# FFN products interleaved by group, gated-convolution units ahead of the x/B units, and a ring of 31 weight slots

## The chip, the cores and the metric

The kernel runs on the 8 cores of one Trainium2 chip, as one program per core. The metric is the device time in microseconds of the slowest core. The span of a core is the time from its first to its last instruction.

## The reference

Two transformer-like blocks run over 256 tokens of width 1024 in float32.

- Block one: RMS norm, one input product, three mixers side by side (a gated spatial unit, a causal attention with forget gates, a cross attention to 256 memory tokens), an output product, and a feed-forward part, `f = square(relu(h @ w_ff1)) @ w_ff2` with 4096 hidden columns, normed and added to the stream.
- Block two: 16 meta tokens go in front (272 rows). After an RMS norm one product gives `z` (1024), `xBC` (2048), `dt` (16) and the two halves `a`, `g` of a gated convolution (1024 each):

```
xbc = silu(causal_depthwise_conv(xbc, 4 taps));  xs, B, C = split(xbc)
y_ssd  = scan over state with dt, A;  y_ssd = norm((y + D*xs) * silu(z))
y_conf = silu(layernorm(causal_depthwise_conv(a * sigmoid(g), 31 taps)))
h = h + [y_ssd, y_conf] @ w_out
h = h + peer_ffn(norm(h));  return norm(h)
```

`peer_ffn` scores 8 heads against two sets of 128 keys, takes the best 16 of each pair, gathers the chosen rows of `w_down` and `w_up` (16384 experts of width 1024) and mixes them.

## The kernel before

Every core computes block one for all 256 tokens, and so it does the x and B columns of block two ("xb units"), which a scan needs for all earlier tokens. From there on each core works for its 32 own tokens: the gated convolution, `C` and `z` need only these tokens and 30 before them (a window of 62, padded to 64 or 96 columns), and then come the output product, the queries, the key scores, and 64 gathers of 128 expert rows (32 of `w_down`, 32 of `w_up`, 512 KB each).

Weights come in units of 128 x 1024 floats (512 KB). A **stream unit** (105 of them, `STREAM`) lands in one of four `raw` slots; ScalarE rounds it to its high part (`hi_to`, line 973), VectorE subtracts to get the low part (`lo_to`, line 1344; for the units in `POOL_LOW` GpSimd does it, line 1909), both into one of three slots `W`; TensorE then makes three products for each tile (`three`, lines 429 to 431; the first units of a stage in `first_pair`). `hi_to` of unit u waits until unit u-3 has been multiplied (`s["unit"]`). The low part of unit u frees its `raw` slot, and SyncE's queue, which is in order, then loads unit u+4. An **own unit** (62 of them, `w_own`) is used as it lands, in plain float32, from a ring of 19 slots (9 in `DEEP`, the 4 of `raw`, 6 in the space of `W`). Eight own units are loaded while the FFN runs.

All engines run programs written out in order. The stages that the change touches are, in order:

- FFN: 32 units of `w_ff1`, then 32 of `w_ff2`. Behind each pair of first units VectorE does relu (`f_relu`), ScalarE squares and rounds (`f_square`), VectorE subtracts (`f_low`, line 1530). All of `F1H`, `F1L` (32 tiles each) is kept. ScalarE squares each pair of the result (line 980) as it is done, in `SQ1`; `tile_sum`, `root`, `inverse` make the norm, and `add_normed` (lines 1513, 1518) adds to the stream `X`.
- xb: 12 units, 24 products of 272 columns each. VectorE takes each out of PSUM, times the norm (line 1595), into `XB`; ScalarE begins the four-tap convolution (line 1210) and `conv_pair` on VectorE adds three taps for two tiles (line 1588, six instructions). ScalarE's and VectorE's work for a unit stands behind the `hi_to` and `lo_to` of later units.
- own: `step_sizes`, four units of C (`own_unit`, line 738, the weights stationary, 96 columns), 16 units `glu` (`tiled_unit`, line 819, tokens stationary), `decay_sums`, `fold` (line 829), `decays` (lines 769, 774), eight units of z (line 738), `turn_inputs`, `c_times_b`, `mixed_states`, layer-norm sums (`stat_sum`, line 810). GpSimd makes the 31-tap products (lines 1964, 1972) that VectorE sums (`long_conv`, line 1637); `decayed` (lines 1655, 1658) weighs the decays `LK`.
- 16 units of the output product, 16 of the queries with `scores(0)` after the tenth, the choice (`choose`) on VectorE, the gathers on GpSimd's queue (lines 1995, 2004), the products with the gathered rows (line 944) and the last norm.

## Time and profile before

| | us |
|---|---|
| median of three runs (lowest, highest) | 627.43 (624.51, 628.96) |
| the profiled execution | 619.94 |
| span of its slowest core (core 0) | 618.1 |
| spans of all cores | 608.8 to 618.1 |
| TensorE, VectorE, ScalarE, GpSimd busy on core 0 | 530.6, 352.7, 260.8, 111.1 |

The profile is that of core 0. All times in rows are microseconds from the start of its span unless a row names another core. A busy TensorE is not TensorE at its peak: the ends of its instructions are modelled, and they overlap. PEclk is the granted clock as a share of 2.4 GHz, 0.5 being 1.2 GHz.

### The profile page before, as it was taken

What the parts mean: (1) busy time and instruction counts of PE and PEld (TensorE: products, weight loads), DVE (VectorE), ACT (ScalarE), POOL (GpSimd) and SP (SyncE); (2) the same over time, 40 slices, a digit from 0 to 9 for tenths busy, and PEclk for the clock granted to TensorE, in tenths of its full rate; (3) what the DMA queues carried; (4) which work ended last, traced back from release to release, by engine and by line L of the source; (5) the groups of instructions that cost most, each with busy time, mean ns of one, the idle gap of its engine ahead of it and who ended that gap; (6) DMA issues with size and microseconds to landing.
All of it is one profiled execution on the core that took longest, in us unless ns stands there. A gap on an engine that the chain in (4) does not pass through costs nothing.

```text
span 618.1 us, 9194 instructions; the slowest of 8 cores (608.8 to 618.1 us)
## 1 busy us (share of the span) xinstructions
PE 530.6 (86%) x3699; PEld 420.8 (68%) x3699; DVE 352.7 (57%) x626; ACT 260.8 (42%) x435; POOL 111.1 (18%) x111
## 2 busy tenths in 40 slices
PE   7999999999899999999999798999999914445545
PEld 3899877786699999999999498956893312000000
DVE  3976665553976666644545798415933435935333
ACT  5649654455656555644443563424520203020003
POOL 0100000000000000000000123156400067677600
PEclk9997999999999999999999998998768855565568
DMA  8764322233168885676556354699648769999991
GB/s 272 261 204 139 103 69 68 73 132 104 34 188 290 247 295 186 183 212 184 194 171 204 99 174 137 179 333 340 238 125 261 270 182 325 328 334 327 328 317 41
DMA packets 35468, 125.97 MB, mean 204 GB/s; under 512 B 4226, under 2 KB 5122, under 8 KB 35298
## 3 DMA queue, kind: packets, MB, share of 16 engines
q1 hardware_dynamic: 25778, 91.14, 46.1%
q0 software_dynamic: 9216, 33.56, 16.7%
q8 instruction: 29, 0.48, 0.3%
q10 hardware_dynamic: 432, 0.69, 0.3%
q14 instruction: 13, 0.11, 0.1%
HBM read 125.24 MB, written 0.13 MB: 203 GB/s over the span
## 4 chain that ended last, share of the span: by engine, by line
PE 61%; DVE 12%; issue 11%; DMA 9%; POOL 3%; ACT 2%; DVEq 0%; SPq 0%; POOLq 0%; ACTq 0%
PE ps L429 13%; PE ps L431 13%; PE ps L430 13%; DMA spare<-in_w_up,plain 4%; DMA DEEP<-in_w_up,plain 3%; PE ps L819 2%; PE ps L617 2%; PE ps L738 2%; DVE plain L1588 1%; DMA raw<-in_w_in 1%; PE ps L472 1%; DVE W L1344 1%; PE ps L829 1%; DMA DEEP<-in_w_down,plain 1%; POOL DEEP L2004 1%
## 5 line engine op out<-in xcount | busy, mean ns | idle before, releaser
L1344 DVE TENSOR_TENSOR W<-raw,W 128x1024 fp32r<-128x1024 f32 x101 | 122.8, 1223 | 94.1 <-ACT W L973 94.1
L973 ACT ACTIVATE W<-raw 128x1024 fp32r<-128x1024 f32 x105 | 110.1, 1055 | 80.3 <-PE ps L431 63.6
L429 PE MATMUL ps<-XH,W 128*128 128x256 f32 (+1 forms) x360 | 104.2, 289 | 2.5 <-DVE W L1344 2.4
L430 PE MATMUL ps<-XL,W 128*128 128x256 f32 (+1 forms) x360 | 103.5, 287 | 0.0
L431 PE MATMUL ps<-XH,W 128*128 128x256 f32 (+1 forms) x360 | 102.8, 286 | 0.0
L429 PEld LDWEIGHTS ps<-XH,W 128*128 128x128 f32 x360 | 69.2, 192 | 3.5 <-issue 2.6
L429 PE MATMUL ps<-F1H,W 128*128 128x256 f32 x256 | 71.5, 279 | 0.0
L430 PE MATMUL ps<-F1L,W 128*128 128x256 f32 x256 | 71.5, 279 | 0.0
L431 PE MATMUL ps<-F1H,W 128*128 128x256 f32 x256 | 71.5, 279 | 0.0
L431 PEld LDWEIGHTS ps<-XH,W 128*128 128x128 f32 x360 | 69.6, 193 | 0.0
L430 PEld LDWEIGHTS ps<-XL,W 128*128 128x128 f32 x360 | 69.4, 193 | 0.0
L1923 POOL MEMSET plain<- 128x36 f32 x1 | 0.1, 137 | 327.8 <-DVE X L1518 327.8
L430 PEld LDWEIGHTS ps<-F1L,W 128*128 128x128 f32 x256 | 48.1, 188 | 0.0
L431 PEld LDWEIGHTS ps<-F1H,W 128*128 128x128 f32 x256 | 48.1, 188 | 0.0
L429 PEld LDWEIGHTS ps<-F1H,W 128*128 128x128 f32 x256 | 48.1, 188 | 0.0
L944 PE MATMUL ps<-spare,plain 128*32 128x512 f32 x68 | 24.8, 947 | 23.5 <-DMA spare<-in_w_up,plain 15.5
L944 PE MATMUL ps<-DEEP,plain 128*32 128x512 f32 x60 | 23.2, 1041 | 25.0 <-DMA DEEP<-in_w_up,plain 17.7
L1319 ACT ACTIVATE plain<-plain,small 128x2 f32<-128x2 f32 x16 | 4.6, 295 | 77.4 <-DVE raw L1840 43.7
L944 PEld LDWEIGHTS ps<-DEEP,plain 128*32 128x32 f32 x60 | 3.1, 139 | 45.5 <-issue 29.4
L944 PEld LDWEIGHTS ps<-spare,plain 128*32 128x32 f32 x68 | 3.3, 132 | 42.6 <-issue 32.2
L1840 DVE SCALAR_TENSOR_TENSOR DEEP<-DEEP,late 128x1024 f32<-128x1024 f32 x16 | 19.0, 1222 | 23.4 <-DMA DEEP<-in_w_down,plain 23.4
L1840 DVE SCALAR_TENSOR_TENSOR raw<-raw,late 128x1024 f32<-128x1024 f32 x16 | 19.0, 1222 | 21.3 <-DMA raw<-in_w_down,plain 21.3
(319 smaller groups left out, 1102.2 us busy)
## 6 DMA issues: line engine op xcount, KB each, us to landing
raw<-in_w_ff SPq DMA_DIRECT2D x64, 512.0 KB, 4.2
DEEP<-in_w_own SPq DMA_DIRECT2D x32, 512.0 KB, 9.8
spare<-in_w_own SPq DMA_DIRECT2D x18, 512.0 KB, 12.3
raw<-in_w_in SPq DMA_DIRECT2D x17, 512.0 KB, 6.9
raw<-in_w_xb SPq DMA_DIRECT2D x12, 512.0 KB, 4.3
raw<-in_w_own SPq DMA_DIRECT2D x12, 512.0 KB, 7.8
raw<-in_w_out SPq DMA_DIRECT2D x8, 512.0 KB, 3.5
raw<-in_w_kv SPq DMA_DIRECT2D x4, 512.0 KB, 3.6
```

Source lines behind the costliest of these rows:

```text
L429: e.matmul(out, wh, xh, start=first, stop=False, skip_group_check=shared)
L430: e.matmul(out, wh, xl, start=False, stop=False, skip_group_check=shared)
L431: return e.matmul(out, wl, xh, start=False, stop=last, skip_group_check=shared)
L472: e.matmul(outs[n], wh, xh[:, k, 0:n_cols], start=first, stop=False, skip_group_check=True)
L617: t = e.matmul(ps[o][lo:lo + 64, i * 128:i * 128 + 128], src[:, q, h * 64:h * 64 + 64], PT[:, n % 4, q * 128:q * 128 + 128], start=q == 0, ...
L738: t = e.matmul(out if x.shape[2] == WIDE else wide(out), ring(u)[:, k * 128:k * 128 + 128], moving, start=k == 0, stop=k == 7)
L819: t = e.matmul(ps[banks[half_]][at:at + m, :], x, ring(own_number(u))[:, 512 * half_:512 * half_ + 512], start=c < places, stop=c >= n - p ...
L829: t = e.matmul(out if src is GFOLD else wide(out), src[:, 128 * m:128 * m + 128], sum_parts, start=True, stop=True)
L944: t = e.matmul(ps[(3, 5)[half_]][at:at + OWN, :], A[:, i % (2 * BATCH), :], ring(up_slot(i))[:, 512 * half_:512 * half_ + 512], start=i < ...
L973: e.activation(parts_at(u)[0], source(u), ACT.Copy).then_inc(s["hi"], 1)
L1344: e.tensor_tensor(low_, source(u), high_, ALU.subtract).then_inc(s["lo"], 1)
L1840: e.scalar_tensor_tensor(ring(down_slot(i)), ring(down_slot(i)), 1.0, XREP, ALU.mult, ALU.mult, accum_out=HS[:, i:i + 1]).then_inc(s["u_do ...
```

## The change

- FFN: `w_ff1` and `w_ff2` are one stream of 32 blocks of two units. After three "up" blocks, "down" and "up" alternate, and three "down" blocks end it. A down block multiplies two hidden tiles into all 8 result tiles, which stay in four PSUM banks; the last is ordered by result tile, so that both its units are counted as done at its eighth. `F1H` and `F1L` keep 6 tiles instead of 32.
- The space goes to own units: ring of 31 slots (`DEEP` 14, `raw` 4, `W` 6, `EARLY` 7), and 21 own units are loaded during the FFN, two for every five stream units.
- The 16 glu units, with C behind them, come ahead of the xb units. C is multiplied with tokens stationary (`c_unit`, 64 rows), z as well (`tiled_unit`, 32 rows) behind the xb units; both need a fold (`fold_c`, `fold_z`).
- The xb units come in another order (B first), from inputs that are normed beforehand (`XN`), so that line 1595's copies go; `conv_pair` reads PSUM.
- The dt products, decays and C times B stand between the xb units on TensorE, and their parts between `lo_to` and `conv_pair` on VectorE and ScalarE. `POOL_LOW` becomes xb units 0, 1, 8 and 10.
- 10 and 14 slots for gathered rows instead of 8 and 10.

```diff
-STREAM = [..., ("w_ff1", 32), ("w_ff2", 32), ("w_xb", 12)]
+STREAM = [..., ("w_ff", 64), ("w_xb", 12)]
+FFN = [("up", 0), ("up", 1), ("up", 2)]
+for _g in range(3, GROUPS_FF):
+    FFN += [("down", _g - 3), ("up", _g)]
+FFN += [("down", GROUPS_FF - 3), ("down", GROUPS_FF - 2), ("down", GROUPS_FF - 1)]
...
+            def ffn_down(g):       # TensorE
+                e.wait_ge(s["f_lo"], g + 1)
+                for n in range(2):
+                    weights(AT_FF["down", g] + n)
+                    for j in range(8):
+                        t = ffn_part(g, n, j, g == 0 and n == 0 and j % 2 == 0, False)
                     t.then_inc(s["unit"], 1)
+            def ffn_last(g):
+                for j in range(8):
+                    for n in range(2):
+                        t = ffn_part(g, n, j, False, n == 1)
+                        if j == 7:
+                            t.then_inc(s["unit"], 1)
+                    if j in (1, 3, 5):
+                        t.then_inc(s["wo"], 1)
...
+            for b, (kind, g) in enumerate(FFN):       # ScalarE
+                hi_to(U_F + 2 * b + 3)
+                hi_to(U_F + 2 * b + 4)
+                if b and FFN[b - 1][0] == "up":
+                    f_square(FFN[b - 1][1])
+            for j in range(4):
+                if j < 3: e.wait_ge(s["wo"], 4 + j)
+                else: e.wait_ge(s["unit"], U_XB)
+                square(SQ1[:, 2 * j:2 * j + 2, 0:256], pair(ps[j][:, :]))
+                if j < 2: weighted(j, j, "post_ffn")
...
+            for b, (kind, g) in enumerate(FFN):       # VectorE
+                lo_to(U_F + 2 * b + 3)
+                lo_to(U_F + 2 * b + 4)
+                if b and FFN[b - 1][0] == "up":
+                    f_relu(FFN[b - 1][1])             # ends with f_low(g - 1)
...
+            first_pair(U_XB, ...)                     # TensorE, behind glu and C
+            fold_c(); fold(1, (3, 4), GFOLD, FOLDW[:, :]); dt_product()   # dt_product waits for cx
+            for n in range(2, 12):
+                h_unit(U_XB + n, ps[XB_BANKS[n % 6]][:, 0:SEQ], C272)
+                if n == 3: step_sizes()
+                if n == 5: decay_sums()               # waits for dt_v 3
+                if n == 6: decays(0); decays(1)
+                if n == 7: decays(2)                  # waits for ld 1
+                if n == 9: c_times_b()
...
+            for n in range(12):                       # ScalarE
+                hi_to(min(U_XB + n + 3, NU))
+                e.wait_ge(s["unit"], U_XB + n + 1)
+                e.activation(XO[:, at, :], ps[...], ACT.Identity, bias=..., scale=...)
+                if n == 4: step_decays()
+                if n == 6: silu_pair(0); silu_pair(1); silu of CC
+                if n == 8: decay(0); decay(1); decay(2)
+                if n == 10: silu_pair(2); silu_pair(3)
...
+            for n in range(12):                       # VectorE
+                lo_to(min(U_XB + n + 3, NU))
+                if n % 2: conv_pair(n // 2)
+                if n == 1: CX (cx 1); gates 4 to 7
+                if n == 5: DT, DX (dt_v 2 and 3, behind dt_a 4)
+                if n == 6: long_conv(4); RR
+                if n == 7: decay_logs(0); decay_logs(1)      # ld 1, 2
+                if n == 10: decayed(0); decayed(1); decayed(2)
```

Here several lines of the diff are written as one.

## Rows read from the trace of the kernel before

**Rows 1.** Windows: stretch, length, each engine's busy time (instructions), PEclk, DMA share, GB/s.

```profile
200.00:240.00 40.00, 40.00 (x339) 40.00 (x338) 25.68 (x29) 22.97 (x29) 0.00 (x0) 1.00 0.86 281
...
380.00:390.00 10.00, 9.74 (x66) 9.50 (x67) 6.80 (x16) 3.74 (x5) 2.40 (x1) 0.83 0.49 172
390.00:400.00 10.00, 10.00 (x82) 10.00 (x81) 6.16 (x14) 2.98 (x5) 2.40 (x1) 1.00 0.37 127
...
560.00:580.00 20.00, 9.94 (x24) 1.08 (x20) 6.49 (x14) 0.69 (x3) 15.29 (x16) 0.59 1.01 330
```

**Rows 2.** TensorE's timeline: start, duration, line, tile, [idle before <-releaser].

```profile
348.59 0.28 PE L431 MATMUL ps<-F1H,W 128*128 128x256 f32 x1
...
442.07 2.31 PE L793 MATMUL ps<-plain 128*16 128x32 f32 x24 [0.55 <-ACT plain L1257]
445.10 1.10 PE L786 MATMUL ps<-cst,plain 128*128 128x128 f32 x8 [0.72 <-ACT plain L1243]
...
456.54 1.13 PE L802 MATMUL ps<-plain 128*64 128x32 f32 x32
...
462.62 1.91 PE L819 MATMUL ps<-raw,plain 128*32 128x512 f32 x12
...
481.26 1.05 PE L819 MATMUL ps<-spare,plain 128*32 128x512 f32 x4 [1.81 <-DMA spare<-in_w_own]
```

**Rows 3.** The chain of waits in the own stage: start, duration, what.

```profile
410.13 7.02 PE ps L819 x32
417.14 2.07 PE ps L760 x18
419.21 1.85 PE ps L829 x16
...
430.04 1.75 PE ps L769 x4
```

**Rows 4.** GpSimd's timeline: two low parts, a 31-tap product, the first gather.

```profile
376.11 2.57 POOL L1909 TENSOR_TENSOR W<-raw,W 128x1024 fp32r<-128x1024 f32 x1 [3.18 <-ACT W L973]
...
394.26 2.40 POOL L1909 TENSOR_TENSOR W<-raw,W 128x1024 fp32r<-128x1024 f32 x1 [5.75 <-ACT W L973]
...
423.77 2.14 POOL L1972 TENSOR_TENSOR plain<-plain,vec 128x992 f32<-128x992 f32 x1
...
495.03 1.14 POOL L1995 DMA_INDIRECT DEEP<-in_w_down,plain  x1 [18.92 <-DVE plain L1826]
```

**Rows 5.** VectorE's timeline: FFN's group 0, the last add, convolution pairs, a copy.

```profile
186.10 0.68 DVE L1530 TENSOR_TENSOR F1L<-plain,F1H 128x512 fp32r<-128x512 f32 x1
...
357.50 1.29 DVE L1518 TENSOR_TENSOR X<-X,plain 128x512 f32<-128x512 f32 x2
...
374.29 4.69 DVE L1588 SCALAR_TENSOR_TENSOR plain<-plain,vec 128x272 f32<-128x272 f32 x6
...
380.74 2.55 DVE L1588 SCALAR_TENSOR_TENSOR plain<-plain,vec 128x272 f32<-128x272 f32 x6
...
396.07 0.44 DVE L1595 TENSOR_TENSOR plain<-ps,plain 128x272 f32<-128x272 f32 x1 [2.56 <-PE ps L431]
```

**Rows 6.** The page's part 5: low and high parts, count | busy, mean ns | idle before.

```profile
L1344 DVE TENSOR_TENSOR W<-raw,W 128x1024 fp32r<-128x1024 f32 x101 | 122.8, 1223 | 94.1 <-ACT W L973 94.1
L973 ACT ACTIVATE W<-raw 128x1024 fp32r<-128x1024 f32 x105 | 110.1, 1055 | 80.3 <-PE ps L431 63.6
```

**Rows 7.** ScalarE's timeline: behind the FFN, and the step sizes.

```profile
348.91 0.60 ACT L980 ACTIVATE plain<-ps 128x512 f32<-128x512 f32 x1 [1.68 <-PE ps L431]
349.40 0.83 ACT L1142 ACTIVATE plain<-ps,vec 128x256 f32<-128x256 f32 x2
...
403.19 1.28 ACT L1213 ACT_TABLE_LOAD   x1
...
406.98 0.33 ACT L1219 ACTIVATE small<-small,cst 128x48 f32<-128x48 f32 x1
```

**Rows 8.** Windows of core 3, columns as in the first group.

```profile
445.00:455.00 10.00, 9.32 (x54) 9.18 (x54) 6.34 (x10) 3.70 (x7) 0.90 (x1) 0.50 0.22 70
```

More of the change, by code:

```diff
@@ L112 @@
         "wo yg yn xa f_relu f_sq f_hi f_lo "
-        "meta_h meta_l pads window xb xi xc xs dts dt_mm dt_a dt_v "
-        "own cx "
+        "wdt_h wdt_l pads window xi xc xs dts dt_mm dt_a dt_v "
+        "own d_early c_a c_mm cx "
         "gx ga sg pr cv "
@@ L796, in mixed_states @@
-            def mixed_states(k):
-                n = chunk[k][1]
-                e.wait_ge(s["lw"], 2 * k + 2)
-                for h in range(16):
-                    out = ps[6][64 * (h % 2):64 * (h % 2) + 64, OWN * (h // 2):OWN * (h // 2) + OWN]
-                    t = e.matmul(out, XTK[k][0:n, 64 * h:64 * h + 64], LK[0:n, k, OWN * h:OWN * h + OWN],
-                                 start=k == 0 and h < 2, stop=k == 2, skip_group_check=True)
-                if k == 2:
-                    t.then_inc(s["y_mm"], 1)
@@ new lines, in mixed_states @@
+            def mixed_states(k, hf):
+                n = chunk[k][1]
+                e.wait_ge(s["lw"], 2 * k + 2)
+                e.wait_ge(s["xt"], k + 3 * hf + 1)
+                for h in range(8 * hf, 8 * hf + 8):
+                    out = ps[4][64 * (h % 2):64 * (h % 2) + 64, OWN * (h // 2):OWN * (h // 2) + OWN]
+                    t = e.matmul(out, XTK[k][0:n, 64 * h:64 * h + 64], LK[0:n, k, OWN * h:OWN * h + OWN],
+                                 start=k == 0 and h < 2, stop=k == 2, skip_group_check=True)
+                if k == 2 and hf:
+                    t.then_inc(s["y_mm"], 1)
@@ new lines, in tensor_program @@
+            XB_BANKS = (6, 7, 0, 1, 2, 3)
+            first_pair(U_XB, [ps[6 + n][:, 0:SEQ] for n in range(2)], 3, XH, XL)
+            fold_c()
+            fold(1, (3, 4), GFOLD, FOLDW[:, :])
+            dt_product()
+            for n in range(2, 12):
+                if n == 4:
+                    e.wait_ge(s["c_a"], 1)
+                if n == 5:
+                    e.wait_ge(s["ga"], 8)
+                if n >= 6:
+                    e.wait_ge(s["xc"], 6 * ((n - 6) // 2 + 1))
+                h_unit(U_XB + n, ps[XB_BANKS[n % 6]][:, 0:SEQ], C272)
+                if n == 3:
+                    step_sizes()
+                if n == 5:
+                    decay_sums()
+                if n == 6:
+                    decays(0)
+                    decays(1)
+                if n == 7:
+                    decays(2)
+                if n == 9:
+                    c_times_b()
@@ new lines, in tensor_program @@
+            for c in range(8):
+                if c == 0:
+                    e.wait_ge(s["xc"], 30)
+                tiled_unit(O_Z + c, (0, 1), XG[:, c, HALO:WIN], c, 8)
+            for k in range(3):
+                turn_inputs(k, 0)
+            for k in range(3):
+                mixed_states(k, 0)
+            for k in range(3):
+                turn_inputs(k, 1)
+            fold_z()
+            stat_sum(1, 3, rows(LNR[:, 1, :], WIDE // OWN), 256)
+            for k in range(3):
+                mixed_states(k, 1)
@@ L1676, in vector_program @@
             for j in range(4):
                 gate(j)
[L1678 to L1691 removed]
+            e.wait_ge(s["fold"], 2)
+            half_out(1, 1, GFOLD)
```

925 lines of the change are left out of this document (459 added, 466 removed).

## The prediction

> **What bounds the kernel now.** I read the spans of the cores, then the windows by stage, then the chain of waits, and then the timelines of TensorE, ScalarE, VectorE and GpSimd across the stages that change. Three regimes follow one another on core 0. In the FFN, TensorE has no gap: 40.00 us busy of 40 at the full 2.4 GHz, one product every 0.118 us or 2.83 us for a unit of 24 [rows 1]. Its last product ends at 348.9 [rows 2]; I call this point T. From T to the output product, which starts at 462.6 or T + 113.7 [rows 2], TensorE, VectorE and ScalarE hand work to each other, and TensorE's own queue is most of the chain [rows 3]. From the first gather at 495.0 [rows 4] the DMA engines are full, 1.01 at 330 GB/s [rows 1]: 64 gathers of 0.524 MB at that rate are 102 us of the 115 us that remain to 610. So what the change can win lies between T and 495.0, and the reader should ask of each edit when TensorE's next instruction becomes ready.
>
> **FFN.** The number of products is the same, so the interleaving itself is worth nothing. It adds two waits. Down block 0 is the seventh unit. The queue before has no gap, so its seventh unit starts 58 x 2.83 us ahead of T, at 184.7. The low part of group 0 is written at 186.1 to 186.8 [rows 5], because VectorE makes it behind the relu of group 1 and two weight parts, and the change keeps this place: TensorE waits 2.1 us. Nothing depended on it before for 26 units. Down block 14 needs group 14's low part, made one block earlier: from the end of down 13's first unit a high part 1.06, a weight's low part 1.22 [rows 6], relu and low part 0.6 each (0.68 with overlap, rows like that of [rows 5]), 3.5 us against one unit of 2.83: a wait of 0.7. Every other block has two blocks of slack. The 13 more own units are 6.8 MB in a stage where 281 GB/s stalled nothing [rows 1]; two per five units asks for 1.4 x 0.524 MB in 2.83 us = 260 GB/s, so I take zero for them. Sum +2.8, say **+3**.
>
> **From T to the first glu unit.** Before, the last square starts at T and takes 0.6 [rows 7], and the stream is added at T + 9.9 [rows 5]. After, ScalarE's queue has the high part of xb unit 1 in front of all four squares, and that waits for the FFN's last unit but one, which is now counted three products before T. So squares begin at T - 0.3 + 1.06 = T + 0.7; four squares (0.55 apart) and two weighted pairs (0.8 each, [rows 7]) end at T + 4.5 instead of T + 0.6: **+3.9**, all on the path. The add ends at T + 13.8; a register load and one product for the window (0.7 by its size) give T + 14.9. Before, xb's first products ran under the same adds. TensorE now has nothing there but warm-up products.
>
> **From the first glu unit to the end of xb.** TensorE's queue, in prices of rows: eight glu units 7.0 [rows 3]; a fold 1.85; `decay_sums` 2.1 (nine products); a 512-column decay product 0.88, half of the 1.75 for two [rows 3]; `c_times_b` 2.3 [rows 2]; an xb unit 24 x 10/82 = 2.9 [rows 1]. In the xb stage the granted clock is 0.83 over the ten microseconds that hold a TensorE gap and what follows it [rows 1]: 3.4 us at 1.2 GHz, 1.7 lost; I add 1.7 behind each long gap.
> - 16 glu units 14.0, square sums 0.6, fold 1.9, C as half of eight glu units 3.5, clock 1.7: T + 36.6. VectorE and ScalarE make the normed input meanwhile, some 15 us of work in 21, hidden.
> - First pair 5.9, two folds 2.8: T + 45.3. `dt_product` waits for `cx`, which VectorE writes behind the first `conv_pair`: wait 1.5. Dt 2.0, units 2 to 5 11.7, step sizes 0.7: T + 61.2.
> - `decay_sums` waits for `dt_v` 3. From the end of unit 4: ScalarE's tap 0.6, its step sizes with two table loads 403.19 to 407.31 = 4.1 [rows 7], the high part of unit 7 1.06, VectorE's low part 1.22 [rows 6], a conv pair 2.55 [rows 5], DT and DX 0.5: 10.0. TensorE has one unit (2.9) to do: **it waits 7.1 us**, to T + 68.3. Before, this same chain ran under the C units.
> - `decay_sums` 2.1, unit 6 2.9 and clock 1.7, three decay products 2.6, unit 7 2.9: T + 80.5. `decays(2)` waits for `ld` 1: from the end of unit 6 (T + 75.0) a tap 0.6, a table load 1.28, three silus 1.4 (by their sizes against the tap), high part, low part, conv pair, log sum 0.7: 8.8; **a wait of 3.3**. Then 0.9, four units 11.7, `c_times_b` 2.3, clock 1.7: T + 100.4.
>
> **From there to the output product.** z is hidden (3.8 us; before, eight z units with weights stationary were on the path). VectorE is 2.3 us late by `decayed`, six instructions of 0.65 by the 512-column price, behind `conv_pair(4)` and `long_conv(6)`; the last conv pair ends at +4.9, its silu at +5.6. Transposes (1.1 each, [rows 2]) in two groups of three with ScalarE's copies between, `mixed_states` (1.1 for each chunk, [rows 2]), `fold_z` and the first sum end at +13.3. The layer norm then took 6.1 us before, from 456.5 to 462.6 [rows 2], 1.1 of it behind a z unit: 5.0. Output product at T + 118.7 instead of T + 113.7: **+5.0**. In this sum TensorE's work alone falls by about 11 us and its start and waits give it back.
>
> **Queries.** The ring of 31 has the ninth query unit in place; before, TensorE waited 1.8 us for it [rows 2]. **-2**. What VectorE does from `scores(0)` to the first gather is the same.
>
> **Gathers.** They are paced by DMA at both depths of slots: 0, with -5 as the bound if 24 slots instead of 18 close the slow start and end, and +1 because two loads share a semaphore.
>
> **A rule that speaks against the change.** A conv pair takes 2.55 us alone and 4.69 while GpSimd makes a low part, 376.1 to 378.7, whereas VectorE's copy out of PSUM at 396.07 takes 0.44 inside GpSimd's next one [rows 4, 5]. The Trainium skill (SBUF — State Buffer, "Who interferes with whom") says that a VectorE instruction with two SBUF inputs and a GpSimd instruction that reads SBUF exclude each other for a whole instruction, and one with at most one SBUF input goes free; the trace agrees.
>
> **Rivals.**
> 1. *The queues keep ahead* (faster). If ScalarE and VectorE are further along than I follow them, the waits of 7.1, 3.3 and 1.5 us and the 3.4 us of clock behind them vanish: -15.3, so 6.0 - 15.3 = -9.3, **618.1**. For it: VectorE is busy 6.16 of 10 us in the xb stage [rows 1], and it loses the copies of line 1595. Against it: each wait is a sum of six instructions in one order; it decides from the point where the 10.0 us chain fits under 2.9 us of products.
> 2. *Port lock* (slower). GpSimd's eight 31-tap products of 2.14 us [rows 4] move from a stretch without weight parts into the xb stage, where VectorE's low parts and the two SBUF-input sums run beside them; GpSimd's two low parts of 2.4 also stand right behind T, beside the sums of squares. Two to four meetings on the path of about 2 us, 5 in all: +11.0, **638.4**. For it: the 4.69. Against: `conv_pair` now reads PSUM.
> 3. *Clock* (slower). Behind gaps core 3 ran ten microseconds at 0.50 while busy [rows 8]. Twelve more microseconds of dense xb products at 1.2 GHz cost +6: +12.0, **639.4**.
> 4. *Deeper gather ring.* The -5 above: +1.0, **628.4**.
>
> **How the numbers follow.** +3 + 5.0 - 2 = +6.0. The profiled execution is 619.94 us (span 618.1), 7.5 below the median of the runs; against its own time it would be 625.9. Against the median, 627.43 + 6.0 = **633.4**. Chances: this sum 0.40 (its own range 628 to 640), the queues keep ahead 0.22, port lock 0.14, clock 0.10, deeper ring 0.14. The range for 8 in 10 reaches from rival 1 to a little beyond rival 3, with the bounds of the unpriced terms: 616 to 645. About 1% (6.3 us) is what a measurement of this kernel can tell from no change. Faster by more: most of rival 1, 0.20. Within: just under half of the sum's own case, rival 4 and the rest of rival 1, 0.36. Slower by more: 0.44.
>
> **What would show it.** TensorE idle 2 us ahead of the first down block; squares at line 980's place starting 0.7 us behind the FFN's last product and the first glu unit about 15 us behind it; a TensorE gap of about 7 us ahead of `decay_sums`, released by VectorE's DX, and one of about 3 ahead of `decays(2)`; output product 119 us behind T; no DMA wait in the query units; the gathers as long as before. I am wrong if the 7 us gap is missing, if the low parts in the xb stage are stretched beyond 1.3 us (port), if PEclk stays under 0.8 over the xb units (clock), or if the gathers shrink by more than 2 us.

## The result and the profile after

The changed kernel takes 643.95 us in the median of 4 runs (639.38 to 650.73) beside 628.13 for the kernel before: ratio 1.041, 95% interval 1.029 to 1.053, +15.8 us. On a second chip (x_base below) it took 635.16 beside 620.84: 1.023 (1.015 to 1.031), +14.3. The forecast was +6.0, and for the first chip 633.4 with a range of 616 to 645. So the sign was right, the time lies inside the range, and less than half of the loss was foreseen. In some executions the cores of one die show a lower granted clock than the rest; those are left out of every ratio, and a kernel with too few others has none.

The spans of the cores of the changed kernel's first profile, with the mean granted clock:

```profile
core 2: 633.1 us, clock 0.840
...
core 5: 642.6 us, clock 0.823
core 6: 622.4 us, clock 0.880
```

The slowest core sets the time, so I cut every core at the same four points: T (end of the FFN's last product), OUT (first output product), G (first gather), end. T and G to end are means over the eight cores (with the longest core), T to OUT the median.

| profile | T | T to OUT | OUT to G | G to end (longest) |
|---|---|---|---|---|
| before | 344.6 | 113.7 | 32.5 | 121.1 (126.8) |
| before, third chip (b_again) | 355.7 | 115.5 | 33.1 | 120.8 (126.1) |
| before, fourth chip (b_third) | 343.8 | 113.5 | 32.3 | 117.5 (120.2) |
| after | 353.3 | 122.4 | 33.3 | 121.2 (126.0) |
| after, second chip (x_base) | 349.9 | 122.4 | 32.3 | 124.4 (128.3) |

T moved by 5 to 9 us, T to OUT by 8.7, OUT to G by nothing, G to end by 0 to 3. The 9 of the first profile is in part lost ahead of the FFN: cores 4 and 5 begin it there at 174.7 and 176.2, where the others begin at 154.8 to 162.4 and the eight of x_base at 156.6 to 162.9. The FFN itself, from its first product to T, takes 184.8 to 185.4 us before and 189.0 to 191.7 after. I read core 6, which had the highest clock. Its windows, columns as in [rows 1]:

```profile
300.00:315.00 15.00, 15.00 (x129) 15.00 (x128) 8.01 (x10) 7.61 (x9) 0.00 (x0) 1.00 0.82 259
347.00:357.00 10.00, 2.61 (x9) 1.45 (x8) 4.60 (x3) 6.02 (x14) 5.85 (x6) 0.71 0.33 107
...
410.00:420.00 10.00, 3.13 (x23) 2.80 (x21) 6.74 (x11) 4.79 (x9) 5.97 (x5) 0.81 0.47 159
420.00:430.00 10.00, 10.00 (x43) 8.49 (x44) 0.26 (x2) 3.03 (x5) 6.30 (x5) 0.68 0.17 52
430.00:440.00 10.00, 6.09 (x31) 4.88 (x31) 6.72 (x11) 2.70 (x5) 4.18 (x3) 0.83 0.33 106
440.00:450.00 10.00, 10.00 (x87) 9.80 (x86) 3.33 (x7) 4.94 (x7) 0.62 (x1) 1.00 0.13 33
```

The FFN is as full as before [rows 1]. In 410:420 TensorE works 3.1 us of 10, and in the ten microseconds behind it a full TensorE gets through 43 products (six of them of 512 columns) at a clock of 0.68, where 440:450 has 87 at 1.00. TensorE's timeline, columns as in [rows 2]:

```profile
354.79 2.07 PE L444 MATMUL ps<-plain,cst 128*128 128x256 f32 x4 [7.39 <-DVE plain L1437]
365.12 4.51 PE L750 MATMUL ps<-EARLY,plain 128*64 128x512 f32 x20 [0.65 <-DVE plain L1629]
...
396.14 0.31 PE L822 MATMUL ps<-XH,WDTP 128*32 128x272 f32 x1 [1.87 <-DVE plain L1722]
418.18 3.45 PE L840 MATMUL ps<-small,plain 16*16 16x16 f32 x18 [6.87 <-DVE small L1740]
...
436.39 1.86 PE L856 MATMUL ps<-plain,cst 128*128 128x512 f32 x2 [3.91 <-DVE plain L1688]
...
469.51 3.63 PE L750 MATMUL ps<-DEEP,plain 128*32 128x512 f32 x12 [2.13 <-ACT plain L1331]
```

With T at 347.4, these are the first glu unit (T + 17.7), `dt_product`, `decay_sums`, `decays(2)` and the output product (T + 122.1). Three waits stand where they were forecast and nearly with their length: 1.87 us (forecast 1.5), 6.87 (7.1), 3.91 (3.3). What was not forecast is what runs behind each: `decay_sums` takes 3.45 us and not the 2.07 of [rows 3], `decays(2)` 1.86 for one product, the first twelve output products 3.63 where [rows 2] have 1.91.

Behind the FFN, ScalarE's, GpSimd's and VectorE's timelines of core 6, to be set beside [rows 7] and [rows 5]:

```profile
347.14 1.06 ACT L1024 ACTIVATE W<-raw 128x1024 fp32r<-128x1024 f32 x1 [4.26 <-PE ps L438]
348.10 0.58 ACT L1031 ACTIVATE plain<-ps 128x512 f32<-128x512 f32 x1
...
348.30 5.09 POOL L1972 TENSOR_TENSOR W<-raw,W 128x1024 fp32r<-128x1024 f32 x2
...
349.93 4.81 DVE L1437 TENSOR_TENSOR plain<-plain 128x512 f32<-128x512 f32 x3 [8.64 <-ACT plain L1031]
```

The high part of xb unit 1 stands ahead of the squares, which start at T + 0.7, both as forecast. But GpSimd's two low parts start at the same time, and VectorE's three sums take 4.81 us. Without the low parts beside them they take about 2.2 (x_port below).

The forecast's sign for the port, a low part in the xb stage stretched beyond 1.3 us, is there too: on core 6 two of VectorE's eight take 1.54 and 1.85 us for 1.22. The longer one begins inside a 31-tap product of GpSimd and is part of the chain ahead of `decay_sums`:

```profile
412.12 2.13 POOL L2006 TENSOR_TENSOR plain<-X,vec 128x992 f32<-128x992 f32 x1
413.48 1.85 DVE L1403 TENSOR_TENSOR W<-raw,W 128x1024 fp32r<-128x1024 f32 x1 [2.53 <-ACT W L1024]
...
417.91 0.21 DVE L1740 SCALAR_TENSOR_TENSOR small<-small 128x48 f32<-128x48 f32 x1
```

So of the 6.87 us some 0.6 are the port's, and the rest is the order of the queues.

### The profile page after: what moved, and what is told of

Read it like the earlier page. It is cut to its first block, busy times and chain, and to the rows that moved or that the text cites. A ratio compares the mean times of both kernels' runs of the same rounds, so it can differ in the third digit from the quotient of the medians.

```text
span 642.6 us, 8966 instructions; the slowest of 8 cores (622.4 to 642.6 us)
## 1 busy us (share of the span) xinstructions
PE 523.3 (81%) x3587; PEld 415.3 (65%) x3587; DVE 347.5 (54%) x617; ACT 259.7 (40%) x433; POOL 108.9 (17%) x108
## 4 chain that ended last, share of the span: by engine, by line
PE 61%; issue 14%; DMA 8%; POOL 7%; DVE 6%; ACT 2%; SPq 2%; POOLq 0%; DVEq 0%; ACTq 0%
PE ps L436 13%; PE ps L438 13%; PE ps L437 13%; DMA DEEP<-in_w_up,X 6%; PE ps L750 2%; POOL DEEP L2063 2%; POOL spare L2054 2%; DMA raw<-in_w_in 2%; PE ps L624 2%; POOL DEEP L2054 1%; PE ps L517 1%; PE ps L516 1%; PE ps L518 1%; POOL raw L2063 1%; PE ps L610 1%
## 5 line engine op out<-in xcount | busy, mean ns | idle before, releaser
L1403 DVE TENSOR_TENSOR W<-raw,W 128x1024 fp32r<-128x1024 f32 x101 | 124.2, 1232 | 134.1 <-ACT W L1024 134.1
L436 PE MATMUL ps<-XH,W 128*128 128x256 f32 (+1 forms) x360 | 106.3, 295 | 0.0
L437 PE MATMUL ps<-XL,W 128*128 128x256 f32 (+1 forms) x360 | 104.4, 290 | 0.0
L438 PE MATMUL ps<-XH,W 128*128 128x256 f32 (+1 forms) x360 | 103.9, 289 | 0.0
L436 PE MATMUL ps<-F1H,W 128*128 128x256 f32 x256 | 72.8, 284 | 2.6 <-issue 1.8
L438 PE MATMUL ps<-F1H,W 128*128 128x256 f32 x256 | 72.7, 284 | 0.0
L436 PEld LDWEIGHTS ps<-XH,W 128*128 128x128 f32 x360 | 70.7, 196 | 0.8 <-issue 0.8
L438 PEld LDWEIGHTS ps<-XH,W 128*128 128x128 f32 x360 | 70.9, 197 | 0.0
L995 PE MATMUL ps<-DEEP,X 128*32 128x512 f32 x96 | 24.5, 1054 | 44.5 <-DMA DEEP<-in_w_up,X 32.7
L995 PEld LDWEIGHTS ps<-DEEP,X 128*32 128x32 f32 x96 | 4.0, 139 | 63.7 <-DVE X L1919 42.8
L1903 DVE SCALAR_TENSOR_TENSOR spare<-spare,late 128x1024 f32<-128x1024 f32 x20 | 23.8, 1229 | 28.3 <-DMA spare<-in_w_down,X 28.3
L1378 ACT ACTIVATE X<-X,small 128x2 f32<-128x2 f32 x16 | 4.6, 295 | 74.3 <-DVE spare L1903 41.9
L436 PE MATMUL ps<-MXH,W 128*128 128x256 f32 x96 | 31.7, 330 | 2.7 <-DVE W L1403 2.7
L429 PE MATMUL ps<-small 128*1 128x256 f32 (+1 forms) x78 | 29.8, 538 | 0.9 <-POOL small L1975 0.9
L437 PE MATMUL ps<-MXL,W 128*128 128x256 f32 x96 | 30.5, 318 | 0.0
```

Of the source, the lines that this page charges most:

```text
L429: e.matmul(ps[bank][0:1, 0:of], one, one.broadcast_to([128, of]), start=True, stop=True)
L436: e.matmul(out, wh, xh, start=first, stop=False, skip_group_check=shared)
L437: e.matmul(out, wh, xl, start=False, stop=False, skip_group_check=shared)
L438: return e.matmul(out, wl, xh, start=False, stop=last, skip_group_check=shared)
L995: t = e.matmul(ps[(3, 5)[half_]][at:at + OWN, :], A[:, i % (2 * BATCH), :], slot_tile(up_slot(i))[:, 512 * half_:512 * half_ + 512], start ...
L1403: e.tensor_tensor(low_, source(u), high_, ALU.subtract).then_inc(s["lo"], 1)
```

## The experiments

All but b_again and b_third, which are the kernel before, are edits of the changed kernel; none leaves out a part of the computation. A warm product is one whose result is not used; it only keeps TensorE at work. Not all runs shared a chip: where stages of different chips are compared, it is between cores whose clock is alike.

**The changed kernel again**, to have it on one chip with the next three.

> The changed kernel again, as it stands, on the chip on which the next three are compared. Theory of waits (the loss is idle time of TensorE behind the FFN's last product, called T, and in the xb stage): on the cores with full clock T to the output product 122 us, T to the first glu unit 17.7, gaps of about 7 us ahead of decay_sums and of 4 ahead of decays(2), ratio to the kernel before about 1.016 on those cores and 1.02 to 1.04 on the slowest one. Theory of the clock (the loss is the low clock of a pair of cores, chance or not): the ratio swings between runs with the granted clock of the slowest core, 1.015 where no core is below 0.80 over T to the output product.

Measured: the row of the table. All eight cores have an undisturbed clock here (0.861 to 0.883) and lie within 122.0 to 123.3 from T to OUT. So the +8.7 is the kernel's and not the clock of a pair of cores, and a ratio of 1.023 is what it costs without them.

**What stands behind the FFN's last product.** x_hi moves ScalarE's high part, x_port GpSimd's low parts, x_start both:

```
# x_hi, ScalarE
-                hi_to(U_F + 2 * b + 4)
+                if b < len(FFN) - 1:
+                    hi_to(U_F + 2 * b + 4)
...
             weighted(3, 3, "post_ffn")
+            hi_to(U_XB + 2)
# x_port, GpSimd
+            e.wait_ge(s["window"], 1)
             lo_to(U_XB + 2)
```

> Two edits ahead of the first glu unit. ScalarE makes the high part of xb unit 1 behind the squares and the weighted copies, not ahead of them; GpSimd makes the low parts of xb units 0 and 1 only once the window is written, not beside VectorE's sums. Theory of waits: the squares start at T instead of T + 0.7, the weighted copies follow 1.1 to 3.9 us earlier, the sums of squares take 2 us instead of 4.8, and the first glu unit starts at T + 11 to T + 13 instead of T + 17.7; T to the output product falls by as much, to 116 to 117. Rival (the start is covered: the normed input and the gates on VectorE and ScalarE bound the stage behind it): the glu units start earlier, but the wait moves to the first pair, and T to the output product falls by under 2. Rival of the clock: longer dense stretches lower the clock and give back half.

> One of the two edits of the start alone: ScalarE makes the high part of xb unit 1 behind the squares and weighted copies. GpSimd's two low parts stay where they are. The forecast's step: squares start at T, and the first glu unit comes 3.9 us earlier, at T + 14. The rival, the port: the sums of squares wait for GpSimd's low part of xb unit 0 all the same and for unit 1's later on, the adds may now meet the second one, and of the 6.6 us that the two edits gave together this one gives 2 or less.

> The other edit of the start alone: GpSimd makes the low parts of xb units 0 and 1 only once the window is written. The high part of xb unit 1 still stands ahead of the squares. Theory of the port: VectorE's three sums of squares take 2.0 to 2.3 us instead of 4.81, the clock's loss in the sum over the partitions (2.07 for 1.13) may go too, and the first glu unit starts at T + 14 to T + 15 instead of T + 17.7. The rival, ScalarE's order: the sums wait for the squares anyway, under 1 us gained.

| kernel | first glu unit | first xb pair | T to OUT | ratio |
|---|---|---|---|---|
| x_base | T + 17.7 | T + 37.9 | 122.4 | 1.023 (1.015 to 1.031) |
| x_hi | T + 11.8 | T + 32.0 | 116.0 | one run, 630.83 |
| x_port | T + 15.8 | T + 37.9 | 123.3 | one run, 641.73 |
| x_start | T + 11.1 | T + 33.4 | 119.0 | 1.020 (1.012 to 1.027) |

The place of the one part on ScalarE's queue is worth 5.9 us, not 3.9, at the first glu unit, and 6.4 at the output product. A part of this is the port: the three sums of squares are now ahead of GpSimd's low parts and take 0.69, 0.69 and 0.82 us. The rival of x_hi (2 or less) fell. GpSimd's place alone gives 1.9 (T + 15.8, where T + 14 to T + 15 was expected) and loses it again by the first xb pair, so there its rival (under 1 us) was nearer. In x_start the rival that the start is covered said under 2 us; 3.4 arrived, and 5 to 6 had been expected. VectorE's and GpSimd's timelines of x_port, core 6, and VectorE's of x_hi, core 5, show why:

```profile
362.59 4.08 DVE L1429 TENSOR_TENSOR plain<-plain 128x1088 f32<-128x1088 f32 x2
...
362.75 3.34 POOL L1972 TENSOR_TENSOR W<-raw,W 128x1024 fp32r<-128x1024 f32 x1 [14.70 <-DVE plain L1629]
```

```profile
347.08 0.69 DVE L1439 TENSOR_TENSOR plain<-plain 128x512 f32<-128x512 f32 x1 [3.93 <-ACT plain L1031]
...
360.89 2.52 DVE L1431 TENSOR_TENSOR plain<-plain 128x1088 f32<-128x1088 f32 x3
```

The sums of the second set of squares take 2.52 us for three when GpSimd is quiet and 4.08 for two of them beside its low part (all three: 6.59). The stretch is carried by whichever VectorE sum the low part meets, so moving GpSimd behind the window moves it from the first sums to the second. In x_start these also take 6.58 us, and with both edits it is 3 us worse than x_hi with one: 1.4 of them at the first xb pair, the rest by the step sizes. The page of the Trainium skill cited in the prediction (SBUF — State Buffer, "Who interferes with whom") is borne out by 4.81 against 2.2 and by 6.59 against 2.52.

**The two long waits.** x_gaps reorders and removes nothing.

```
# VectorE: the step bias ahead of conv pair 1; DT and DX ahead of unit 7's low part
+                if n == 4:
+                    step_inputs()
                 lo_to(min(U_XB + n + 3, NU))
+                if n == 3:
+                    e.wait_ge(s["dt_mm"], 2)
+                    e.tensor_tensor(t3(DT), ...)
# ScalarE                          # TensorE
-                if n == 4:        -                if n == 7:
+                if n == 3:        +                if n == 8:
                     step_decays()                      decays(2)
```

> Nothing is removed, only reordered: VectorE adds the step bias ahead of conv pair 1 and makes DT and DX ahead of unit 7's low part, ScalarE computes the step decays behind unit 3's tap instead of unit 4's, TensorE does decays(2) behind unit 8 instead of unit 7. Theory of waits: the gap of 7 us ahead of decay_sums falls to 0 to 2, the one of 4 ahead of decays(2) to 0 to 1, the clock's loss behind them (1.7 each) goes too, T to the output product falls by 8 to 13, and the time by as much where no core is disturbed: ratio to the kernel before 0.995 to 1.005 on the full-clock cores. Rival (ScalarE and VectorE are the bound of the xb stage, the gaps only show their lag): new waits of the same sum appear at units 8 to 11 or ahead of the transposes, under 4 us gained.

Measured: ratio 1.014 (1.003 to 1.024), T to OUT 111.2 to 118.8. That is 3.6 to 11 us less than x_base, where 8 to 13 had been expected. From the step sizes to `decay_sums` TensorE takes 7.0 us in place of 13.9: the 6.9 us wait is gone, and the 3.9 ahead of `decays(2)` is 0.9. So the two waits were the order of the queues and not work that an engine could not finish. The rival, new waits in their place, holds for a part: core 2 shows one of 3.7 ahead of `decays(0)`, in the timelines of TensorE and GpSimd:

```profile
422.90 3.78 PE L851 MATMUL ps<-plain,cst 128*128 128x512 f32 x4 [3.66 <-POOL plain L2039]
...
416.48 3.01 POOL L2011 TENSOR_TENSOR plain<-X,vec 128x992 f32<-128x992 f32 x1 [2.32 <-DVE plain L1682]
419.45 2.05 POOL L2036 TENSOR_TENSOR plain<-small,plain 128x512 f32<-128x512 f32 x2
```

The decay products stand behind a 31-tap product that started 2.5 us after their input was there (VectorE's L1715 ended at 413.94). The four decay passes take 3.78 us for 1.75 [rows 3]. The best core (111.2) kept a granted clock of 0.94 from T to OUT, the worst (118.8) had 0.88.

**The clock by itself.** x_keep takes away no wait and fills both long ones with warm products (on core 2 the first stretch became 0.9 us longer by them).

```
                 if n == 5:
+                    keep_warm(4, 8)
                     decay_sums()
...
                 if n == 7:
+                    e.wait_ge(s["xc"], 12)
+                    keep_warm(0, 4)
                     decays(2)
```

> The changed kernel with warm products in its two long waits: 8 of 512 columns ahead of decay_sums (6.6 us at full clock, where TensorE waited 6.9) and 4 ahead of decays(2) (3.3 us, where it waited 3.9). No wait becomes shorter; only the clock behind them may stay up. Theory of the clock (forecast: 1.7 us lost behind each gap; the traces show 10 us at the low clock from decay_sums through the decay products): decay_sums takes 2.1 us instead of 3.45, unit 6 and the decay products run at full clock, T to the output product falls by 3.5 to 6, to 116 to 119. Rival (the low clock there is no effect of the wait): it stays 122.

It ran beside x_slots (the changed kernel but for its gather rings, below) on a chip where every core's clock was below full for part of the time. TensorE of core 2, x_keep and then x_slots:

```profile
424.31 5.15 PE L429 MATMUL ps<-small 128*1 128x512 f32 x11
429.39 2.14 PE L840 MATMUL ps<-small,plain 16*16 16x16 f32 x18
434.47 1.88 PE L851 MATMUL ps<-plain,cst 128*128 128x512 f32 x4
```

```profile
429.50 3.45 PE L840 MATMUL ps<-small,plain 16*16 16x16 f32 x18 [6.69 <-DVE small L1740]
438.09 1.88 PE L851 MATMUL ps<-plain,cst 128*128 128x512 f32 x4
```

From the start of `decay_sums` to `decays(0)` 5.1 us in place of 8.6; from there to `c_times_b` 16.7 in place of 18.3. The low clock behind the two waits costs 5.1 us on this core, not the 3.4 I had put (1.7 each). T to OUT fell to 122.8 in the median from 126.1: 3.3, just under the 3.5 to 6 that were expected, as the warm products take back a part. The rival, that the low clock is no effect of the wait, fell.

**The FFN's waits.** x_ffn lets the second products follow four groups behind.

```
-FFN = [("up", 0), ("up", 1), ("up", 2)]
-for _g in range(3, GROUPS_FF):
-    FFN += [("down", _g - 3), ("up", _g)]
+FFN = [("up", 0), ("up", 1), ("up", 2), ("up", 3)]
+for _g in range(4, GROUPS_FF):
+    FFN += [("down", _g - 4), ("up", _g)]
```

> One edit: the FFN's second products follow four groups behind the first instead of three. Theory of waits: the idle 1.8 us ahead of down block 0 and 0.8 ahead of down block 14 go, and the time from the first FFN product to T is 286.6 to 288 us on the cores without a low-clock stretch before it, instead of 289.5 to 291.6: 2.6 to 3 less. Rival (pace: each down product takes 0.116 us where it took 0.114 in the kernel before, 1.4 us over 768 of them, whatever the order): 1.2 us or less of the 3 come back, and T stays 290. From T on, as in the changed kernel: 122 to 123 us to the output product.

The page's part 5 of x_base, and below it of x_ffn, for the first product of each down step:

```profile
L436 PE MATMUL ps<-F1H,W 128*128 128x256 f32 x256 | 72.9, 285 | 2.6 <-issue 1.8
```

```profile
L436 PE MATMUL ps<-F1H,W 128*128 128x256 f32 x256 | 71.9, 281 | 0.0
```

The forecast's 2.1 and 0.7 are 1.8 and 0.8, and both go. From the first FFN product to T x_ffn takes 186.0 to 187.0 us; x_base takes 189.0 to 189.3 on four cores and 191.2 to 191.5 on four, and the kernel before 184.8 to 185.4. (The 286.6 to 291.6 us of the expectation count from a product of block one, on core 6 of x_base the one at 56.2.) On the slower four of x_base the clock fell behind the FFN's wait (0.89 in 175 to 190 on core 1), so the interleaving costs 4.2 us on some cores and about 6.3 on others, and x_ffn takes back 2 to 3 and about 5 of it. The rival said that only 1.2 would come back; that fell. But its pace is real: the down products start 0.1183 us apart in x_base and in x_ffn and 0.1167 apart in the kernel before, 1.2 us over 768 of them, and that is most of what x_ffn still has over the kernel before. Why they are slower stays open; the up products kept 0.1187 to 0.1188. The 13 extra loads ended no wait of TensorE that shows.

**All of it together**, then with what each trace showed next. x_all has x_start, x_gaps, x_ffn and six warm products ahead of the output product. x_best adds three moves (the last two are named in one line, their code left out):

```
# GpSimd: the decay products TT between 31-tap products 4 and 5
-            long_products(range(4, 6))
+            long_products(range(4, 5))
...
+            long_products(range(5, 6))
             lo_to(U_XB + 9)
# VectorE: CX ahead of conv_pair(0)     # TensorE: squares' sum behind glu unit 6
```

> The edits of the two runs above together, and two more: the FFN's second products follow four groups behind the first instead of three (the wait of 2 us ahead of down block 0 and of 0.8 ahead of down 14 should go: T 2 to 3 us earlier), and six 512-column warm products stand ahead of the output product (its first six units took 3.6 us at half clock against 1.9 in the kernel before: -1.5). Theory of waits: the savings add up, 5 + 10 + 2.5 + 1.5 = 19 us less than the changed kernel, that is 0.985 of the kernel before. Rival (one shared bound, VectorE and ScalarE): they do not add, and the sum stays under 12 us. Rival of the clock: TensorE's granted clock over T to the output product falls below 0.85 on all cores once the idle time is gone, and takes half back.

> All the edits that x_all had, and three more, each against a wait that its trace showed: GpSimd makes the decay products (TT) ahead of the 31-tap product 5 instead of behind it (TensorE waited 3.6 us for them ahead of decays(0), and its clock fell behind that wait); VectorE writes CX ahead of conv pair 0 (TensorE waited 1.87 us for it ahead of dt_product); the sum of the second set of squares stands behind glu unit 6 instead of 4 (2.0 us wait). Theory of waits: 3.6 + 1.9 + 1.5 less, and 2 to 4 more where no clock is lost behind them: T to the output product 104 to 107 us instead of 113 to 117, ratio to the kernel before 0.985 to 0.99. Rival (VectorE and GpSimd are the bound of the xb stage now): new waits in place of the old, T to the output product 110 or more, ratio 1.00.

x_all: ratio 1.002 (0.999 to 1.006), T to OUT 112.9 to 117.1 at a granted clock of 0.91 to 0.96 there, OUT to G 31.2. x_best: 614.32 beside 620.13, ratio **0.990 (0.984 to 0.996)**, T to OUT 103.7 to 106.8, eight under the kernel before. x_all fell short of its 19 us (12.7 by the ratios, just above the 12 of its rival; the rival of the clock, under 0.85, fell), and its traces named the rest, 3.6 ahead of `decays(0)`, 1.9 ahead of `dt_product` and 2.0 in the glu units. x_best took most of it (1.2 to 2.8 are left ahead of `decays(0)`), and with it the rival of one shared bound, T to OUT 110 or more, fell. In x_best G to end is 125.8 in the mean, 4.7 over the kernel before, which takes back more than half of the eight.

x_best2 has two warm products in place of six. It ran on three chips.

> As x_best, with two warm products of 512 columns ahead of the output product instead of six. In x_best the six took 4.9 us and TensorE was still busy with them 2.1 us after the layer norm's result was there. The output product starts 2 to 2.5 us earlier, T + 101.5 to 104.5 on cores with full clock; ratio to the kernel before 0.985 to 0.988. Rival (the clock falls in the short rest of the wait): the first units of the output product take 3.6 us again and 1.2 of it is lost, ratio 0.99.

> x_best2 again, on a chip beside its twin with the shallower rings. First gather to the end 125 in the mean, one to four cores at 127 to 132 with the DMA engines idle for 5 to 10 us some 50 us behind the first gather. T to the output product 101.5 to 104 where the clock is undisturbed. Ratio to the kernel before 0.985 to 0.99.

> x_best2 a third time, beside the next kernel on one chip. First gather to the end 123.5 to 126 us in the mean over the cores, one to four cores with a hole of 5 to 12 us in the DMA some 45 to 55 us behind the first gather, and on those cores ScalarE waiting 12 to 19 us ahead of the copy of the second half's scores. Ratio to the kernel before 0.98 to 0.99 where the clock is undisturbed.

T to OUT 104.4 to 109.4, 101.6 to 104.8 and 104.0 to 109.0; ratios 0.999 (0.993 to 1.005), none (one execution alone could be used, 607.98 us; the median of all five was 623.5 beside 620.0) and 0.989 (0.984 to 0.994). The 2 us of the warm products is there in T to OUT on the second of them (102.7 in the median for x_best's 105.6); the ratio of the first missed what I expected, on the chip whose clock was lower for all kernels.

**The gathers.** The step of the prediction said 0. Three profiles of the kernel before have 117.5 to 121.1 us from G to the end, the kernels with the changed ring 121.2 to 125.9 in the mean and single cores up to 135.

> The kernel before again, with a profile from the chip on which the next three run. T at 342 to 349 us on the eight cores, T to the output product 113 to 114 where the clock is undisturbed, output product to first gather 30.5 to 32.6, first gather to the end 120 to 127 (121 in its first profile). The repeat of the changed kernel had 120 to 128 there. If the stage from the first gather on has the same length here as in x_slots and x_keep, it takes no part in the loss; if it is 3 us shorter here, the deeper ring costs 3 us.

> The changed kernel with the gather rings of the kernel before, 8 slots for the first matrix's rows and 10 for the second's, instead of 10 and 14. Forecast's own step (paced by DMA at both depths): first gather to the end unchanged within 1 us in the mean over the cores, ratio to the kernel before 1.02. Rival (the deeper ring helps): 3 to 5 us longer. Rival (the deeper ring hurts, by more transfers in flight): 3 us shorter.

> The kernel before with a profile from the same chip as the next three. First gather to the end 121 us in the mean over the cores, as in its two profiles so far (121.1, 120.8), with the DMA engines idle under 2 us in the mean between the first gather and the last. If it is 124 or more here, that stage depends on the chip and not on the kernel.

> The changed kernel with gather rings of 8 and 10 slots again, on this chip. Deeper ring costs time: first gather to the end 120 to 121.5 in the mean over the cores, no core above 126, where the changed kernel with 10 and 14 slots had a mean of 121.2 to 125.8 in nine profiles and single cores up to 135. Rival (the holes come from the rest of the change, its code or its order): mean 124 or more, a core over 128.

> x_best2 with gather rings of 8 and 10 slots instead of 10 and 14. Deeper ring costs time: no hole of more than 4 us in the DMA, first gather to the end 121 in the mean, the slowest core 4 to 8 us earlier, ratio to the kernel before 0.975 to 0.982. Rival (the rings don't matter, the holes fall on cores by chance in every kernel): the same as x_best2b within 1 us in the mean.

The edit of all three is `NU_SLOT, NV_SLOT = 8, 10`. G to end in the mean (longest core): third chip, before 120.8 (126.1), x_slots 120.0 (122.2), x_keep with the deep rings 122.2 (128.0); fourth chip, before 117.5 (120.2), x_slots_b 124.2 (128.6), x_best2b 123.5 (130.2), x_best3 122.0 (127.7). x_slots_b contradicts the theory that the rings' depth is the cost; x_slots is 2.2 under x_keep, and x_best3 1.5 under x_best2b. So what the depth costs, 0 to 2 us, is not settled. x_best3's ratio is 1.005 (1.000 to 1.010); in its profile two cores ran at 0.82 from T to OUT and took 112.5 where the others took 101.8, so that ratio does not price the rings. What many of the traces show is a hole, a stretch in which the DMA engines are not full. Windows of x_best's cores 2 and 4:

```profile
525.00:535.00 10.00, 4.06 (x16) 0.59 (x16) 9.69 (x30) 0.59 (x2) 2.00 (x2) 0.50 0.56 202
535.00:545.00 10.00, 5.61 (x24) 0.91 (x24) 9.20 (x23) 1.17 (x4) 6.90 (x6) 0.60 0.56 162
...
525.00:535.00 10.00, 2.96 (x14) 0.69 (x16) 3.96 (x9) 2.37 (x5) 7.85 (x8) 0.50 0.99 317
535.00:545.00 10.00, 3.18 (x16) 0.34 (x8) 3.28 (x10) 1.39 (x2) 7.59 (x7) 0.50 1.02 324
```

Core 2's DMA is at 0.56 for 20 us and it ends 8.6 us later than core 4. Followed back on core 2, in GpSimd's, VectorE's, ScalarE's and TensorE's timelines ("remote" means that the trace shows no instruction that released it):

```profile
522.12 1.17 POOL L2065 DMA_INDIRECT spare<-in_w_down,X  x1 [11.03 <-DVE spare L1912]
...
536.57 0.94 POOL L2065 DMA_INDIRECT DEEP<-in_w_down,X  x1 [9.27 <-DVE X L1898]
...
518.12 0.17 DVE L1904 TENSOR_REDUCE X<-X 128x1 f32<-128x16 f32 x1 [24.04 <-ACT X L1377]
...
515.13 0.38 ACT L1356 ACTIVATE plain<-ps 128x256 f32<-128x256 f32 x1 [17.94 <-remote]
...
497.29 1.11 PE L958 MATMUL ps<-raw,plain 128*32 128x128 f32 x16 [2.69 <-issue]
```

The gathers wait twice: 11.0 us for slots that VectorE's dot products free, and VectorE waits 24.0 us there for ScalarE's gate values, which stand in its queue behind the copy of the second scores; then 9.3 us for the second half's indices, which VectorE makes from these scores. ScalarE copied them at 515.1, and TensorE's record of the scores is at 497.3. On core 4 that copy follows 1.3 us behind. It is not these two cores alone. Of the 152 cores in the 19 profiles up to here, 19 have DMA engines idle for 9 us or more, rounded, between 20 and 90 us behind G (the missing share of each microsecond, added up). On 17 of the 19 ScalarE's copy starts more than 4 us behind TensorE's last record of the scores, and on none of the 96 cores with less than 3 us idle. TensorE reaches these products late because VectorE's copy of query block 5 stands behind the first dot products, which wait for gathered rows. x_early moves it, and begins the choice for the second half one batch earlier.

```
+            half_out(5, 1, FOLD)
             for n in range(n_batches):
                 hidden(n)
-                if n == 0:
-                    half_out(5, 1, FOLD)
                 if n == 1:
                     gates(0)
-                if n > 1:
+                if n > 0:
                     next(others, None)
```

> x_best2 with two moves on VectorE's queue in the gather stage: the copy of query block 5 stands ahead of the first dot products (which wait for the first gathered rows) instead of behind them, and the steps that choose the second half's picks begin one batch earlier. Theory (the hole in the DMA is the second half's indices coming late: TensorE's last query products, held back by that copy until rows have landed, fall into the time in which the DMA engines are full, where their results reached ScalarE up to 18 us late): fold 5, the second scores and the transposes are done 10 us earlier, ahead of the full stretch, no wait of ScalarE over 4 us there, no core with a hole over 3 us, first gather to the end at most 124 on every core, 4 to 8 us less on the slowest. Rival (the hole is the DMA's own, by the order of the gathers): as x_best2c.

Measured: 616.53 us in the median of four beside 627.2 (two executions that can be used, 616.6 and 613.9, too few for an interval) and 622.56 for its twin x_best2c. G to end 121.4 in the mean and 122.6 on the longest core, where the twin has 122.4 and 127.9. The second scores are copied right behind TensorE's products, core 4:

```profile
491.03 0.38 ACT L1356 ACTIVATE plain<-ps 128x256 f32<-128x256 f32 x1 [1.28 <-PE ps L958]
```

and the window of its slowest core 3 that answers to the hole holds 0.90:

```profile
540.00:550.00 10.00, 6.78 (x32) 1.16 (x32) 9.79 (x24) 0.89 (x3) 7.16 (x8) 0.59 0.90 271
```

The copy starts 5.8 to 7.3 us behind G on all eight cores, and the engines' idle time by the count above is 1.2 to 3.2 us on each. ScalarE still waits up to 15 us "remote" on two cores, where 4 at most had been expected, but no longer for what the gathers need. So the hole follows from the second scores being late, by the count over all traces and by this one profile of an edit that takes it away; which of the edit's two moves did it, and why TensorE's results reach another engine up to 19 us late while the DMA engines are full, is not shown.

The holes are not all of the longer stage. x_base's cores have 3.5 us of such idle time in the mean where the kernel before has 2.6, but 124.4 us for 121.1, and its longest core (core 1, 128.3 us) has none beyond 2 us. Its window from 21 us behind G on, and that of core 0 of the kernel before from 20 us on, both 70 us long:

```profile
530.00:600.00 70.00, 20.17 (x80) 3.44 (x80) 36.51 (x104) 7.81 (x17) 46.15 (x47) 0.51 1.00 320
...
515.00:585.00 70.00, 30.75 (x88) 4.18 (x88) 39.05 (x110) 10.55 (x21) 47.90 (x47) 0.60 0.99 331
```

The engines are as full and move 3% less. Of the 35 cores (of the 152) with 126 us or more, 12 have under 5 us of idle DMA by the count above, and ten of these are core 1. The cause of their length stays open.

## Why the prediction was wrong in its size

Four terms of the sum were too small and one gain did not come; the waits themselves were nearly right.

- **What bounds the kernel**: right. The FFN stayed without gaps but for the two waits, TensorE's queue is the chain from T to OUT, and every edit of it moved OUT.
- **FFN, +3**: the two waits were right (1.8 and 0.8). Mis-sized: +4.2 on some cores and about +6.3 on others. "The interleaving itself is worth nothing" was wrong by 1.2 us, the slower pace of the down products, and on the second group the clock fell behind the first wait, some 2 us. I had charged that loss behind the long gaps of the xb stage only.
- **T to the first glu unit, T + 14.9**: measured T + 17.7. Squares at T + 0.7 as foreseen; the term "+3.9, all on the path" is 5.9 by x_hi, the part of the port in it. I had named GpSimd's two low parts beside the sums of squares under rival 2 and left them out of the sum.
- **From there to the end of xb**: waits right to 0.6 us. The term "I add 1.7 behind each long gap" is the one that failed most: from `dt_product` to `decays(2)` the forecast has 37.0 us (T + 46.8 to T + 83.8) with one such term in it, and core 6 of x_base took 40.2; x_keep prices this first one at 3.5 and both at 5.1 for 3.4, on a chip whose clock was already lower. Against that the glu stage came in 1.5 us under its sum and all from `decays(2)` to OUT 1.8 under, so T to OUT ends 3.4 over (122.1 for 118.7).
- **Queries, -2**: the DMA wait of 1.81 [rows 2] went, and the units from fold 3 to the scores take 10.7 us for 12.8 on core 6. But the output product now follows an idle 2.13 us and its units take 11.5 for 9.5. Net 0 for -2. In x_all, with warm products ahead of it, OUT to G is 31.2.
- **Gathers, 0**: right on the first chip, +3 in the mean on the second. On single cores the holes cost up to 10; "paced by DMA" holds only while indices and free slots are there. Most of the +3 is not holes, and its cause is open.
- **The slowest core**: the sum was made for one core and set against the median of the slowest. The 5.3, 8.7 and 3.3 of x_base's row do not add up to 14.3 either, as they fall on different cores.

Of the rivals, the first (queues keep ahead) fell. The second and third each hold a part: the port behind T for some 2 us and in the xb stage for about 1; the clock for some 5 us in the xb stage and 2 in the FFN of some cores. The fourth had the wrong sign, if any. That the time lies inside the range is the width of the range and no merit of the sum: on both chips the loss was more than twice the forecast.

## What to carry to other kernels

Price a wait with what runs behind it: here 6.9 and 3.9 us of idle TensorE cost 5.1 more at the low clock, and a wait of 1.8 ahead of a dense block cost about 2 more on some cores. When work is moved up a queue, look for the one instruction of the old place that is now ahead of the critical chain; one high part of 1.06 us here was worth 6 us. With little but the order of four engines' queues changed (and a few warm products added), +2.3% became -1.0% in x_best and -1.1% in one run of x_best2; another run of x_best2 gave 0.999, and x_best3 1.005. So the loss is gone, and a gain of 1% is seen on two chips and not on two others.

## What the runs showed that I had not expected

- GpSimd's low part and VectorE's sums: the stretch follows the pair wherever it meets. In x_gaps even an operation on 48 columns took 2.24 us beside a 31-tap product, where the one before it took 0.20, in VectorE's and GpSimd's timelines of core 2:

```profile
411.47 0.20 DVE L1713 SCALAR_TENSOR_TENSOR small<-small 128x48 f32<-128x48 f32 x1
411.70 2.24 DVE L1715 SCALAR_TENSOR_TENSOR small<-small 128x48 f32<-128x48 f32 x1
...
411.70 2.18 POOL L2011 TENSOR_TENSOR plain<-X,vec 128x992 f32<-128x992 f32 x1 [5.28 <-DVE plain L1682]
```

- With the DMA engines full, an engine's result reached its reader up to 19 us after the record of its last instruction, in the kernel before too (8.34 us ahead of ScalarE's L1309 on core 1).
- The eight cores of one execution repeat each other's stage times within 0.1 us where the clock does (x_start reaches its first xb pair at T + 33.4 on all eight), so a stage can be compared from a single profile even where whole times differ by 2%.
